# Window attention of a decoder step: first scores between the values' products, output chunks by query half, probabilities scaled on VectorE

### Which function is being tuned?

```python
k, v = _shared_kv(x, pos, ln_kv, w_kv, k_norm)      # keys: rms norm, rope
q = (_rms(x, ln) @ w_q).reshape(B, L, N_HEADS, HEAD_DIM)
q = _rope(_rms(q, q_norm), pos)
...
s = jnp.einsum('...qhgd,...khd->...hgqk', q, k) * (HEAD_DIM ** -0.5)
s = jnp.where(mask, s, NEG_INF)
m = jnp.maximum(jnp.max(s, axis=-1, keepdims=True), sk)
p = jnp.exp(s - m)
denom = jnp.sum(p, axis=-1, keepdims=True) + jnp.exp(sk - m)
o = jnp.einsum('...hgqk,...khd->...qhgd', p / denom, v)
...
x = x + o.reshape(B, L, N_HEADS * HEAD_DIM) @ w_o
x = x + _swiglu(x, ln_ffn[layer], w_ffn_in[layer], w_ffn_out[layer])
```

### Which lines change?

The first query half's transposes and scores (`query_columns(0)`, `pair_scores(0, ...)`) stand between the steps k of the values' product, and the second half's transposes ahead of its last step. The sample's group comes third, and with the first two it makes the first half of the attention; the second half's two groups are transposed and multiplied within the output projection (`late_pair`). The rows of `w_o` are reordered on the host, so that output chunks 0 to 3 need the first query half and the sample's tokens, 4 to 7 the second. The probabilities are scaled by a product on VectorE instead of one activation for each unit on ScalarE. The splits of the output chunks are placed anew on both engines, and the fillers number 4 + 3 + 6 instead of 9 + 3 + 2 + 5 + 6.

```diff
--- before.py
+++ after.py
@@ -156,16 +156,16 @@
 NG = G_SINK + UNITS
 
 
-N_WARM, WARM_MIX, WARM_QUERIES, WARM_PAIR, WARM_NEXT, WARM_TURN, WARM_OUT = 70, 14, 9, 3, 2, 5, 6
+N_WARM, WARM_MIX, WARM_TURN, WARM_PAIR, WARM_OUT = 70, 14, 4, 3, 6
 BANK_SMALL = 4
 Q_BANKS, QT_BANK = (6, 7), 5
 
-SOFT_UNITS = (slice(0, 2), slice(2, 4), slice(4, 6), slice(8, 9), slice(6, 8))
-SAMPLE = 3
+SOFT_UNITS = (slice(0, 2), slice(2, 4), slice(8, 9), slice(4, 6), slice(6, 8))
+SAMPLE = 2
 SCORE_BANKS = (6, 7, 0, 1)
-SOFT_AT = ((6, 0), (0, 0), (6, 256), None, (0, 256))
-PT_BANKS = (2, 3, 3, BANK_SMALL, 3)
-PV_BANKS, PVS_AT = (5, 2), 256
+SOFT_AT = ((6, 0), (0, 0), None, (6, 256), (0, 256))
+PT_BANKS = (2, 3, BANK_SMALL, 3, BANK_SMALL)
+PV_BANKS, PVS_AT = ((5, 2), (0, 1)), 256
 WO_BANKS = (6, 7)
 TOK_AT = 2 * P
 T4_AT = 2 * NL
...
@@ -399,6 +399,7 @@
         neg_m, xa_sum = small[:, 64:64 + UNITS], small[0:N1, 80:81]
         own_rstd, halo_rstd = small[0:N1, 81:82], small[:, 82:83]
         rstd_sq, sample_sq = small[:, 84:88], small[:, 88:92]
+        by_half = lambda ap: ap[:, :, :].rearrange("p (a u j) t -> p a u j t", a=2, u=2)
         Q_PIECES = (slice(0, 2), slice(2, 4), slice(4, KT))
         q_sums, table_warm = small[0:N1, 48:64], small[:, 92:93]
 
@@ -882,21 +883,19 @@
                     last = copy(qs_rep[:, :, n, js, :], src[:, :, :, OWN:N1])
                 last.then_inc(qt_done, 1)
 
-            split_before(N_V1)
+            split_before(N_O1 + 1)
             act.wait_ge(k1_raw, 2)
             S.activation(k1_tmp[:, :, :], k1[:, :, :], ACT.Square).then_inc(k1_sq, 1)
-            split_before(N_V1 + 2)
+            split_before(N_O1 + 2)
             act.wait_ge(k1_sum, 1)
             S.activation(k1_root, ps[:, BANK_SMALL, 0:NL], ACT.Sqrt, bias=eps, scale=1.0 / HD).then_inc(k1_sqrt, 1)
             query_rows(0)
-            split_before(N_O1 + 1)
+            split_before(N_O1 + 3)
             query_root(0)
-            split_before(N_O1 + 2)
             query_rows(1)
+            query_columns(0)
             query_root(1)
             S.activation(table_warm, eps, ACT.Exp)
-            query_columns(0)
-            split_before(N_O1 + 4)
             act.wait_ge(kout_mm, 1)
             copy(kout[0:N1, :], ps[0:N1, BANK_SMALL, 0:2 * P]).then_inc(kout_done, 1)
 
@@ -915,40 +914,37 @@
                 copy(pT[0:N1, at, 0, :], src[0:N1, 0:n, 0, :])
                 copy(pT[:, at, 1, :], src[:, 0:n, 1, :]).then_inc(pt_done, 1)
 
-            def attended(u):
-                act.wait_ge(pv_mm, u + 1)
-                at = slice(u * GROUP, u * GROUP + GROUP)
-                copy(o_hi[:, at, 0:OWN], ps[:, PV_BANKS[u], 0:256].rearrange("p (j q) -> p j q", j=GROUP))
-                copy(o_hi[:, at, OWN:N1], ps[:, PV_BANKS[u], PVS_AT:PVS_AT + 16].rearrange("p (j t) -> p j t", j=GROUP)).then_inc(oatt_done, 1)
-
-            def probabilities(i):
-                act.wait_ge(s1_sums, i + 1)
-                for u in range(SOFT_UNITS[i].start, SOFT_UNITS[i].stop):
-                    last = copy(S1[:, u, 0:NL], S1[:, u, 0:NL], scale=sden[:, u:u + 1])
-                last.then_inc(s1_prob, 1)
-
+            def attended(jp, u):
+                act.wait_ge(pv_mm, 2 * jp + u + 1)
+                at = slice(4 * jp + 2 * u, 4 * jp + 2 * u + 2)
+                last = copy(o_hi[:, at, 0:OWN], ps[:, PV_BANKS[jp][u], 0:P].rearrange("p (j q) -> p j q", j=2))
+                if jp == 0:
+                    src = ps[:, PV_BANKS[0][u], PVS_AT:PVS_AT + 16].rearrange("p (a j t) -> p a j t", a=2, j=2)
+                    last = copy(by_half(o_hi)[:, :, u, :, OWN:N1], src)
+                last.then_inc(oatt_done, 1)
+
+            split_before(N_O1 + 4)
+            exponentials(0)
+            exponentials(1)
+            query_columns(1)
             act.wait_ge(used, N_V1 + 2)
             copy(v_own[0:N1, :], ps[0:N1, 2, 0:2 * P], scale=own_rstd).then_inc(v1_done, 1)
             copy(v_halo[:, :], ps[:, 3, 0:2 * P], scale=halo_rstd).then_inc(v1_done, 1)
-            exponentials(0)
-            query_columns(1)
-            exponentials(1)
-            probabilities(0)
-            probabilities(1)
+            exponentials(2)
             turned(0)
-            exponentials(2)
             turned(1)
             exponentials(3)
-            probabilities(2)
-            probabilities(3)
+            turned(2)
             exponentials(4)
-            turned(2)
+            attended(0, 0)
+            attended(0, 1)
+            split_before(N_O1 + 5)
             turned(3)
-            probabilities(4)
-            attended(0)
+            split_before(N_O1 + 6)
+            attended(1, 0)
+            turned(4)
             split_before(N_O1 + 7)
-            turned(4)
-            attended(1)
+            attended(1, 1)
             split_before(N_FIN1 + 4)
             for k in range(KT):
                 if k == KT // 2:
@@ -1303,7 +1299,6 @@
 
             def pair_scores(jp, pair):
 
-                pe.wait_ge(k1_done, 1)
                 pe.wait_ge(qt_done, jp + 1)
                 if jp:
                     pe.wait_ge(s1_max, pair + 1)
@@ -1317,6 +1312,7 @@
             def cached_scores():
 
                 pe.wait_ge(kout_done, 1)
+                pe.wait_ge(qt_done, 2)
                 for at, cols in ((slice(0, N1), lambda r, x: k1[r, x, 0:N1]), (slice(N1, NL), lambda r, x: kct[r, x, :])):
                     for g in range(NKV):
                         r = slice(32 * g, 32 * g + 32)
@@ -1327,8 +1323,8 @@
             def turn(i):
 
                 pe.wait_ge(s1_prob, i + 1)
-                if i in (2, 4):
-                    pe.wait_ge(pt_done, i // 2 + 1)
+                if i > SAMPLE:
+                    pe.wait_ge(pt_done, i - 1)
                 for n, u in enumerate(range(SOFT_UNITS[i].start, SOFT_UNITS[i].stop)):
                     col = 256 * n
                     pe.transpose(ps[0:N1, PT_BANKS[i], col:col + P], S1[:, u, 0:N1], ident)
@@ -1338,15 +1334,15 @@
             def outputs(i, jp, g):
                 rows, dims = slice(HD * (g % 2), HD * (g % 2) + HD), slice(HD * g, HD * g + HD)
                 pe.wait_ge(pt_done, i + 1)
-                u, col, bank = NKV * jp + g, P * jp, PV_BANKS[g // 2]
-                pe.matmul(ps[rows, bank, col:col + P], v_own[0:N1, dims], pT[0:N1, u, 0, :], start=True, stop=False)
-                pe.matmul(ps[rows, bank, col:col + P], v_halo[:, dims], pT[:, u, 1, :], start=False, stop=True)
+                u, bank = NKV * jp + g, PV_BANKS[jp][g // 2]
+                pe.matmul(ps[rows, bank, 0:P], v_own[0:N1, dims], pT[0:N1, u, 0, :], start=True, stop=False)
+                return pe.matmul(ps[rows, bank, 0:P], v_halo[:, dims], pT[:, u, 1, :], start=False, stop=True)
 
             def sample_outputs_of(pair):
                 pe.wait_ge(pt_done, SAMPLE + 1)
                 for g in (2 * pair, 2 * pair + 1):
                     rows, dims = slice(HD * (g % 2), HD * (g % 2) + HD), slice(HD * g, HD * g + HD)
-                    out, q = ps[rows, PV_BANKS[pair], PVS_AT:PVS_AT + 16], slice(32 * g, 32 * g + GROUP * TD)
+                    out, q = ps[rows, PV_BANKS[0][pair], PVS_AT:PVS_AT + 16], slice(32 * g, 32 * g + GROUP * TD)
                     pe.matmul(out, v_own[0:N1, dims], pT[0:N1, UNITS - 1, 0, q], start=True, stop=False)
                     last = pe.matmul(out, cv[:, dims], pT[:, UNITS - 1, 1, q], start=False, stop=True)
                 last.then_inc(pv_mm, 1)
@@ -1355,8 +1351,14 @@
             query_rows(1)
             pe.wait_ge(x2t_done, 2)
             for k in range(KT):
-                if k == 6:
+                if k == 2:
+                    key_rows()
                     query_columns(0)
+                if k == 4:
+                    pair_scores(0, 0)
+                    pair_scores(0, 1)
+                if k == KT - 1:
+                    query_columns(1)
                 c, i = N_V1 + k // 4, (k % 4) * 2 * P
                 if k % 4 == 0:
                     whole_ready(c)
@@ -1365,28 +1367,20 @@
                     last = pe.matmul(ps[0:n, bank, 0:2 * P], hkv[:, k, cols], w, start=(k == 0), stop=(k == KT - 1))
                 if k % 4 == 3:
                     last.then_inc(used, 1)
-            key_rows()
-            pair_scores(0, 0)
-            pair_scores(0, 1)
+            cached_scores()
+            pair_scores(1, 0)
+            pair_scores(1, 1)
             pe.wait_ge(v1_done, 2)
-            keep_warm(PT_BANKS[0], WARM_QUERIES)
-            query_columns(1)
-            keep_warm(PT_BANKS[0], WARM_PAIR)
-            pair_scores(1, 0)
-            cached_scores()
-            keep_warm(PT_BANKS[0], WARM_NEXT)
-            pair_scores(1, 1)
+            keep_warm(PT_BANKS[0], WARM_TURN)
             turn(0)
             turn(1)
+            turn(SAMPLE)
+            keep_warm(PV_BANKS[0][0], WARM_PAIR)
             for g in range(NKV):
                 outputs(g // 2, 0, g)
```

(86 more changed lines are left out.)

### What did one profiled run look like?

One profiled execution on the slowest core, in us unless ns is written; L12 is line 12 of the kernel. 1 busy time (PEld: TensorE's weight loads), 2 busy tenths in 40 slices (PEclk: granted clock), 3 DMA queues, 4 the chain that ended last, 5 costly groups with the idle time before them and its releaser, 6 DMA issues.

```text
span 613.8 us, 11885 instructions; the slowest of 8 cores (608.3 to 613.8 us)
## 1 busy us (share of the span) xinstructions
PE 589.0 (96%) x3911; PEld 524.4 (85%) x3911; DVE 449.3 (73%) x668; ACT 355.7 (58%) x568; POOL 126.2 (21%) x139
## 2 busy tenths in 40 slices
PE   8989999999999998999899999999999988999996
PEld 8979998999999988999799999999996665666663
DVE  4679466677758775777789877757668756999982
ACT  5554235434553446557577666656465677988870
POOL 0143031302240222023425554530020100000000
PEclk9998999999999999999899999999999998999999
DMA  7894153553555262363899977756627986899970
GB/s 218 233 319 154 35 158 119 178 167 111 166 196 172 62 209 74 106 206 126 260 332 343 324 226 220 238 176 209 214 93 234 341 275 224 248 324 341 319 276 19
DMA packets 35411, 126.52 MB, mean 206 GB/s; under 512 B 4233, under 2 KB 4510, under 8 KB 35352
## 3 DMA queue, kind: packets, MB, share of 16 engines
q1 hardware_dynamic: 33120, 118.56, 60.0%
q0 software_dynamic: 1936, 6.90, 3.5%
q10 hardware_dynamic: 296, 0.30, 0.2%
HBM read 122.97 MB, written 3.03 MB: 205 GB/s over the span
## 4 chain that ended last, share of the span: by engine, by line
PE 79%; DVE 6%; DMA 5%; issue 4%; ACT 3%; POOL 1%; SPq 0%; DVEq 0%; ACTq 0%; POOLq 0%
PE ps L1008 22%; PE ps L1009 11%; PE ps L1001 10%; PE ps L1003 10%; PE ps L1002 10%; DMA w_raw<-in_wr 3%; PE ps L1010 3%; PE ps L1047 3%; PE ps L1046 3%; DMA row_raw<-in_xrow 2%; DVE w_lo L1476 1%; PE ps L1365 1%; ACT w_hi L643 1%; PE ps L1071 1%; PE ps L1254 1%
## 5 line engine op out<-in xcount | busy, mean ns | idle before, releaser
L1476 DVE TENSOR_TENSOR w_lo<-w_raw,w_hi 128x1024 fp32r<-128x1024 f32 x77 | 97.6, 1270 | 28.0 <-ACT w_hi L643 27.8
L643 ACT ACTIVATE w_hi<-w_raw 128x1024 fp32r<-128x1024 f32 x78 | 82.0, 1053 | 34.9 <-DMA w_raw<-in_wr 10.8
L1476 DVE TENSOR_TENSOR lo<-raw,hi 128x1024 fp32r<-128x1024 f32 x48 | 57.8, 1219 | 6.3 <-ACT hi L643 6.1
L1008 PE MATMUL ps<-x2g,hi 128*128 128x392 f32 x182 | 54.5, 361 | 1.8 <-DVE lo L1476 1.5
L643 ACT ACTIVATE hi<-raw 128x1024 fp32r<-128x1024 f32 x48 | 49.8, 1054 | 2.1 <-PE ps L1003 1.4
L1009 PE MATMUL ps<-x2g,lo 128*128 128x196 f32 x208 | 48.8, 255 | 0.0
L1476 DVE TENSOR_TENSOR w_lo<-raw,w_hi 128x1024 fp32r<-128x1024 f32 x32 | 38.6, 1219 | 4.5 <-ACT w_hi L643 4.1
L1008 PE MATMUL ps<-x2g,w_hi 128*128 128x392 f32 x126 | 39.5, 373 | 1.4 <-DVE x2g L1480 0.8
L1009 PEld LDWEIGHTS ps<-x2g,lo 128*128 128x128 f32 x208 | 39.3, 190 | 0.0
L1001 PE MATMUL ps<-S_hi,xr_hi 128*128 128x192 f32 (+1 forms) x128 | 36.6, 286 | 1.8 <-DVE u_hl L1480 1.3
L643 ACT ACTIVATE u_hl<-ps,gain 128x192 fp32r<-128x192 f32 (+1 forms) x32 | 14.1, 447 | 39.8 <-PE ps L1003 39.8
(11 more groups left out here) (382 smaller groups left out, 1839.4 us busy)
## 6 DMA issues: line engine op xcount, KB each, us to landing
raw<-in_w SPq DMA_DIRECT2D x84, 512.0 KB, 8.2
w_raw<-in_wr SPq DMA_DIRECT2D x64, 512.0 KB, 4.3
w_raw<-in_w SPq DMA_DIRECT2D x37, 512.0 KB, 7.0
more_raw<-in_w SPq DMA_DIRECT2D x31, 512.0 KB, 11.3
row_raw<-in_xrow SPq DMA_DIRECT2D x4, 512.0 KB, 10.7
s<-in_state POOLq DMA_DIRECT2D x4, 512.0 KB, 5.9
out_st_s<-s POOLq DMA_DIRECT2D x4, 512.0 KB, 5.3
dec<-in_dec POOLq DMA_DIRECT2D x4, 384.0 KB, 4.5
```

Source lines behind the costliest of these rows:

```text
L643: copy = lambda out, src, **kw: S.activation(out, src, ACT.Copy, **kw)
L1008: pe.matmul(out, w[0], x, start=first, stop=False)
L1476: tt = lambda out, a, b, op: V.tensor_tensor(out, a, b, op)
```

### What were the times without the change?

| what | before |
|---|---|
| time, median of 3 | 612.33 us |
| profiled execution: its time / span | 615.35 / 613.8 us |
| spans of the 8 cores | 608.3 to 613.8 us |
| busy: TensorE (PE) | 589.0 us, 96% |
| busy: VectorE (DVE) | 449.3 us, 73% |
| busy: ScalarE (ACT) | 355.7 us, 58% |
| mean granted TensorE clock, core 0 | 0.988 of full |
| DMA, mean over the span | 206 GB/s |

### Faster or slower?

Change in run time: +0.47%.

The changed kernel took 615.63 us (median of 5 executions, 613.35 to 679.85) against 612.33 us before (5 executions, 611.2 to 612.66): ratio 1.0047, 95% interval 1.0024 to 1.0069, slower by about 0.5%. A later reading of the same kernel gave a ratio of 1.0013 (0.998 to 1.0045): a loss is not certain there, but a gain of 3.7 us is excluded by both readings.

What follows compares the result with a forecast made beforehand. TensorE, waiting in a chain of small softmax steps, was taken to set the time; the projection starting about 4.3 us earlier, less a 0.5 to 1 us stall, was netted at 3.7 us: 608.6 us, range 606.4 to 611.0 us.

Steps and rivals of the forecast that it cites:

- a gain of 3.7 us: Whole kernel: net gain after the projection's earlier start and the late chunk's stall, giving 608.6 us.
- the size of the early splits' stall: ScalarE ahead of the keys' square: first output chunk may land late and stall the keys' sums by some 0.5 to 1 us.
- the projection's stretch, put at nothing: Behind the projection's start: TensorE has nearly nothing to wait for, 86.6 of the last 91.8 us busy; no loss term given.
- The projection was forecast to start 4.3 us earlier: Output projection on TensorE: waiting only for the first query half and the sample, it starts about 4.3 us earlier.
- the first scores 3.4 us: First scores on TensorE: starting after four of eight value steps, near 478.2 us, 3.4 us earlier.
- the value steps between the scores fill waits: Attention on TensorE: the rest of the values' product fills waits between softmax steps; no separate size given.
- VectorE has room for the scaling: Softmax scaling: moves from ScalarE (four units 1.49 us) to VectorE at about 0.6 us a pair, where there is room.
- What is won at the start of the projection does reach the end: From the projection's start, 498.92 us before the change, to the kernel's end: what is won there should reach the end.
- The clock: Uncertain term: clock 0.81 in the 9 us behind this stage, a loss of about 1.7 us that can vanish or grow.
- The strongest way to the other side: Attention: late chunk delays all cores, second half's scores wait for ScalarE, low clock hits softmax; near 614 us; slower 0.05.

### Why was the prediction wrong?

**The main cause of the outcome.** The change puts splits of weight chunks ahead of steps that the rest waits for, in two places, and the two together ate the gain. On the slowest core the attention took 35.3 us, where 32.2 us were possible, and the projection 16.2 instead of 14.7 us: 51.5 us for both, against 51.4 us before.

The first place: the first two output chunks are split ahead of the keys' square and root, while their weights are still in flight. ScalarE stood 5.07 and 1.97 us for them on the slowest core. Three moved lines of that kind (two on ScalarE, one on VectorE), put alone into the kernel before, took it from 613.9 to 617.1 us (ratio 1.0059). Taken out of the changed kernel, they left 612.79 us, against 613.88 us with them and 613.9 us for the kernel before (ratio 0.9983).

The second place: five chunks are split behind the second query half's last copy and ahead of the addition to the residual, for which TensorE waits at the projection's end. With two of these splits moved behind the addition and one more moved back, on top of the first repair, the kernel took 610.37 us instead of 612.96 us, against 613.8 us before (ratio 0.9945). So in time the second place was worth 2.6 us and the first 1.1 us, and with both mended 3.4 us of the forecast 3.7 us are there.

**The first step that failed: the size of the early splits' stall.** The prediction had seen the first early split and the chunk's held buffer, and gave "some 0.5 to 1 us" for it, with no difference between cores. The term was mis-sized in two ways. It counted one early split, and the diff has two: the second stands ahead of the keys' root. And a stall that hangs on a landing chunk is not one number for eight cores: the root's delay runs from 0.3 us (root 6.9 us after arrival, against 6.6 us before the change) to 4.1 us (10.7 us), as the restarted stream gets 327 GB/s in its first 4 us on the one core and 187 on the other. The metric is the slowest core, so the largest stall counts: the spans' range widened from 5.5 us (608.3 to 613.8) to 8.8 us (605.2 to 614.0) while their mean fell by 2.2 us.

The Trainium skill, "HBM Reference", section Specifications, says that the two cores of a pair share their memory's bandwidth, about 358 GB/s for each when both stream. The traces fit only in part: over the first 8 us after arrival three cores of the changed kernel got 355 to 368 GB/s, and five got 237 to 275, well below that share. Whether the low rates come from a partner that streams at the same moment, no run here shows.

**The second step that failed: the projection's stretch, put at nothing.** The prediction held that behind the projection's start there is nearly nothing to wait for, and gave no term for the transposes, copies and splits of the second query half that now run inside it. Its stretch grew from 14.7 to 16.2 us on every core. VectorE and ScalarE have five chunks to split behind the second query half's last copy, and the addition to the residual stands behind them; that copy began 5.0 us after the projection's first product before (503.93 against 498.92 us) and 6.7 us after it now (504.28 against 497.58 us, both on the slowest core). With the splits placed later the stretch fell to 14.8 or 14.9 us on six cores.

**What was right.** The projection was forecast to start 4.3 us earlier, and the first scores 3.4 us; without the early splits the attention takes 32.2 instead of 36.7 us where the clock is full, 4.5 us less, and the first scores start 15.9 instead of 19.4 us after the arrival, 3.5 us earlier. With the early splits, on the slowest core, they started after 19.4 us as before. That the value steps between the scores fill waits held. That VectorE has room for the scaling held only in part: without the early splits TensorE still waited 2.1 us for the third group's scaled probabilities on the slowest core. What is won at the start of the projection does reach the end, once nothing behind it waits longer: the rest took 98.7 to 100.5 us in the kernels compared.

**The clock** was named as the uncertain term, and it took part of the gain. The kernel before had 36.7 us of attention on every core, at the full clock. In two traces of the kernel with the early splits out, two and four of the eight cores needed 33.6 to 34.6 instead of 32.2 us; on the one looked at closely the clock was 0.66 and 0.50 of full in two windows of 4 us, where another core had 1.00. That is likely why 3.1 us less of attention on the slowest core gave only 1.1 us of time. Against it stands a gain that nobody forecast: with the splits at the projection's end moved as well, the low clock behind the projection (mean 0.91 over 20 us on five of eight cores) was gone on all cores. The Trainium skill, "TensorE: Matmul & The Clock Gate", section "HAM oscillation", says that gaps in which the engine waits for data bring the clock down to half. The traces bear this out only in part: a wait of 2.07 us came just ahead of the fall, but the core that kept the full clock had the same wait. That the removed fillers are the reason was argued, not run.

**The rivals.** The strongest way to the other side, as the prediction had it, was that the late chunk holds up keys and first scores on all cores, the second half's scores wait for ScalarE, and a low clock falls on the softmax; it gave 614 us, and a slower kernel had a chance of 0.05. Its first part is what happened, but unevenly: the keys' root came 0.3 to 4.1 us later by core. The second half's scores waited 1.5 us for ScalarE's copies. The low clock fell into the attention on one core of the eight, not the slowest. The projection's 1.5 us stood in no rival. What stays open: the changed kernel's two readings, 1.0047 and 1.0013, do not say more exactly how large the loss is. The profiled execution of before was itself 3 us above its median (its slowest core arrived at 462.2 us), so the two traces, equal on the slowest core, explain that the gain is gone and not each tenth of the loss.

### What carries over to other kernels?

Preparation of later data (a cast, a split, a copy) belongs in an engine's order only where its data have landed on every core: here the early place won 0.5 us on the quickest cores and lost 3.1 us on the slowest. An engine's idle time ahead of a chain step is no room for such work unless the transfer behind it is done: look at when the buffer was freed and at the rate after a restart. On many cores compare the same stretch on every core, as a mean can fall while the slowest core stays. And when a step is moved later, look for what is queued behind it on its engine: here five splits passed on nearly all of a copy that came 1.7 us later in its stretch (a stretch of 16.2 instead of 14.7 us).

### What did the runs show of the hardware that was not expected?

Cores that restart their weight streams at the same point of the program do not get equal rates: 327 GB/s in the first 4 us for one that restarted at 457.4 us of its own span, 187 GB/s for one at 462.3 us. The kernel before shows the same on its slowest core (186 GB/s in the 4 us from 462.2 us); it only did not wait for it.

TensorE's lower clock, which in the kernel before fell behind the stage on six of eight cores (0.81 in the 9 us from the first product of the second feed-forward layer), can fall into the stage on some cores and not on others of the same execution, with the same wait ahead of it. On the core looked at it cost 2.8 us there (2.3 us in the attention, 0.5 us in the projection), and 1.4 us came back, as the clock was full in the rest.
